# A hybrid HGRN2 / gMLP / MLP block on eight cores: issue order, PSUM banks and weight loads re-arranged in the mixer, at the start and at the end

### What is the reference?

```python
h = rmsnorm(x, norm_mix)                       # D_MODEL 2048, 2048 tokens, batch 4
q, f_pre, inp, g, u, v, gate_a, gate_b = split(h @ w_in)
f = lb + (1 - lb) * sigmoid(f_pre);  k = 1 - f
o = hgrn2_scan(silu(q), k, inp, log(f))        # 8 heads of 128 x 128 state, decay per key
o = rmsnorm(o, hgrn_norm) * silu(g)            # per head
y_a = o @ w_a_out
u = gelu(u);  v = layernorm(gelu(v))
y_b = (u * spatial(v, w_spatial, b_spatial)) @ w_b_out    # 8 heads, chunks of 128 positions
x = x + (sigmoid(gate_a) * y_a + sigmoid(gate_b) * y_b) @ w_o
x = x + square(relu(rmsnorm(x) @ w_ff1)) @ w_ff2          # D_FF 8192, in four quarters
x = x + sigmoid(rmsnorm(x) @ w_ple_gate) * (p @ w_ple_proj)
return rmsnorm(x, norm_final)
```

### What does the change do?

- Recurrence: the first half of a head's scores moves from right behind the transposes, at the end of a round, to the head of the next round, one group of matmuls later; `kv` of the second half moves behind the next group.
- Banks: the spatial products of heads 2 to 7 take banks 4 to 7 in turn, and `bt` takes one of the banks of the large groups. The bias row goes to another buffer and is read in as soon as the last scan is done.
- The layer norm of v is parted: its statistics (`vst`) stand ahead of the spatial products in the list, the scaling (`vn`) behind them.
- Merge: all four gate groups of tile 0 and all four of tile 1 are issued around the second half of the spatial products, and only then the branch products of tiles 0 and 1. Tile 1 has gate buffers of its own. x is read in again after the merge of tile 1.
- Start: the first weight pieces wait for chunks of the input (the second for chunk 1, the third for chunk 4, the fourth for chunk 8, the fifth and sixth for chunk 12 and 13), and the sums of squares of the second half move from GpSimd to VectorE.
- End: VectorE issues a tile's gate product just ahead of its sum, no longer one tile ahead; the scaling of the first half is spread over tiles 19 to 30, ahead of each gated addition; the last half is stored tile by tile.

```diff
--- before
+++ after
@@ -127,8 +127,9 @@
             if 0 <= a < NH:
-                out += [[("spre", a), ("attn", a, 1)], [("kv", a, 0), ("kv", a, 1)], [("intra", a, 0), ("intra", a, 1)],
-                        [("inter", a, 0), ("inter", a, 1), ("sqo", a)], [("on", a)], [], [], []][k]
+                out += [[("attn", a, 0), ("spre", a)], [("attn", a, 1), ("kv", a, 0)],
+                        [("kv", a, 1), ("intra", a, 0), ("intra", a, 1)], [("inter", a, 0), ("inter", a, 1), ("sqo", a)],
+                        [("on", a)], [], [], []][k]
             if k == 4:
@@ -141,7 +142,7 @@
             if 0 <= b < NH:
-                out += [[], [], [], [], [], [], [("tk", b)], [("tkp", b), ("attn", b, 0)]][k]
+                out += [[], [], [], [], [], [], [("tk", b)], [("tkp", b)]][k]
             if X < NH:
@@ -150,13 +151,16 @@
                 out.append(("v", *values[g]))
+                if g == 1:
+                    out.append(("wmask", 0))
+                if g in (5, 6):
+                    out.append(("bt", g - 5))
+                if g and values[g - 1][1]:
+                    out.append(("vst", values[g - 1][0]))
+                out += [("sp", h, 0) for h in {9: (0,), 10: (1,), 12: (2,), 13: (3, 4), 14: (5, 6), 15: (7,)}.get(g, ())]
                 if g and values[g - 1][1]:
                     out.append(("vn", values[g - 1][0]))
-                if g == 1:
-                    out.append(("wmask", 0))
-                if g in (6, 7):
-                    out.append(("bt", g - 6))
-                out += [("sp", h, 0) for h in {9: (0,), 10: (1,), 12: (2,), 13: (3, 4), 14: (5, 6), 15: (7,)}.get(g, ())]
+    out.append(("vst", 7))
     out.append(("vn", 7))
@@ -265,18 +269,19 @@
-    BT = rxf(6144)
+    BT = ACC
...
-    TMPA = [RX[:, 14336 + i * 512:14336 + (i + 1) * 512] for i in range(4)]
+    TMPA = [[RX[:, at + i * 512:at + (i + 1) * 512] for i in range(4)] for at in (14336, 7168)]
...
+    FINISH = {19 + k: range(k * 4 // 3, (k + 1) * 4 // 3) for k in range(12)}
@@ -289,12 +294,14 @@
         for st in ORDER:
-            if st[0] in ("V", "fp", "f", "q", "g", "v"):
+            if st[0] in ("V", "fp", "f", "q", "g", "v", "bt"):
                 out[st] = p % 4
                 p += 1
-            elif st[0] in ("tkp", "tk", "spre", "attn", "kv", "sp", "bt"):
+            elif st[0] in ("tkp", "tk", "spre", "attn", "kv") or st[0] == "sp" and st[1] < 2:
                 out[st] = 4 + small % 2
                 small += 1
+            elif st[0] == "sp":
+                out[st] = 4 + st[1] % 4
             elif st[0] == "on":
...
@@ -534,22 +541,26 @@
         gate(0, 0, 1)
+        gate(0, 1, 0)
+        gate(0, 1, 1)
         for h in range(4):
             spatial(h, 1, (1, 3, 5, 7)[h])
-        gate(0, 1, 0)
+        e.wait_ge(*loaded("mg", 1))
+        gate(1, 0, 0)
+        gate(1, 0, 1)
         for h in range(4, 8):
             spatial(h, 1, (1, 3, 5, 7)[h - 4])
-        gate(0, 1, 1)
-        e.wait_ge(*loaded("mab", 0))
+        gate(1, 1, 0)
+        gate(1, 1, 1)
         e.wait_ge(*DVE.after("oz", 7, 1))
-        branch(0, 0, 0)
-        e.wait_ge(*DVE.after("spm", 7, 0))
-        branch(0, 0, 1)
-        branch(0, 1, 0)
-        e.wait_ge(*DVE.after("spm", 7, 1))
-        branch(0, 1, 1)
-        merged(0)
-        for n in range(1, 16):
+        for n in range(2):
+            e.wait_ge(*loaded("mab", n))
+            for hf in range(2):
+                branch(n, hf, 0)
+                e.wait_ge(*DVE.after("spm", 7, hf))
+                branch(n, hf, 1)
+            merged(n)
+        for n in range(2, 16):
             e.wait_ge(*loaded("mg", n))
...
@@ -790,9 +801,9 @@
                     e.wait_ge(*PE.after("g" + name, n, hf))
-                    if n:
-                        e.wait_ge(*DVE.after("m", n - 1, hf))
-                    e.activation(out=TMPA[2 * g + k], in_=PS[b0 + 2 * k][:, :], func=AF.Sigmoid).then_inc(
+                    if n >= 2:
+                        e.wait_ge(*DVE.after("m", 0 if n == 2 else n - 1, hf))
+                    e.activation(out=TMPA[n == 1][2 * g + k], in_=PS[b0 + 2 * k][:, :], func=AF.Sigmoid).then_inc(
                         *ACT.on("sg" + name, n, hf))
@@ -832,12 +843,10 @@
 
-        sigmoid(0)
         for hf in range(2):
...
                 t = 16 * hf + n
-                if t < 31:
-                    sigmoid(t + 1)
+                sigmoid(t)
                 e.wait_ge(*DVE.after("xadd", "pg", n, hf))
@@ -879,9 +888,11 @@
                             op0=ALU.mult).then_inc(*DVE.on("raw", c))
-            if c >= 2:
-                accumulate("x", c - 1, 0)
-        accumulate("x", 15, 0)
+            for hf in range(2):
+                if c >= 2:
+                    accumulate("x", c - 1, hf)
+        for hf in range(2):
+            accumulate("x", 15, hf)
 
...
@@ -1138,12 +1152,16 @@
         rstd(("f2", 3))
-        gate(0)
         for t in range(32):
...
             gt = GT[t % 2]
-            if t < 31:
-                gate(t + 1)
+            gate(t)
+            if n >= 2:
+                accumulate("pg", n - 1, hf)
+            elif t == 16:
+                accumulate("pg", 15, 0)
+            for c in FINISH.get(t, ()):
+                finish(c, 0)
             e.wait_ge(*ACT.after("gts", n, hf))
@@ -1152,28 +1170,12 @@
                 *DVE.on("xadd", "pg", n, hf))
-            if n >= 2:
-                accumulate("pg", n - 1, hf)
-            elif t >= 16 and n == 0:
-                accumulate("pg", 15, 0)
-            if t >= 20:
-                finish(t - 20, 0)
-            if t >= 28:
-                finish(t - 16, 0)
         accumulate("pg", 15, 1)
...
     def pool_program(e):
-        def accumulate_x(n):
-
-            e.wait_ge(*ACT.after("sq", "x", n, 1))
-            if n >= 2:
-                e.wait_ge(*POOL.after("acc", "x", n - 1, 1))
-            e.tensor_tensor(out=SQ[1] if n == 15 else ACC[:, 512:1024], in0=ACC[:, 512:1024], in1=SQ[1], op=ALU.add).then_inc(
-                *POOL.on("acc", "x", n, 1))
-
         def load(j):
@@ -1182,15 +1184,14 @@
             cols = slice((p % 2) * 2048, (p % 2 + 1) * 2048)
+            if p:
+                e.wait_ge(*XL[piece_of((0, 1, 4, 8)[p])].after("x"))
             e.dma_start(out=WS[p // 2][:, cols], in_=wb_d[p // 2][:, cols]).then_inc(*UL[p].on("w"))
-        for n in range(1, 11):
-            accumulate_x(n)
+        e.wait_ge(*XL[piece_of(13)].after("x"))
         for p in range(2):
...
         load(3)
-        for n in range(11, 16):
-            accumulate_x(n)
         for j in range(4, 8):
...
@@ -1241,20 +1242,21 @@
             e.dma_start(out=XT[:, 2 * i:2 * i + 2, :], in_=xpv[:, 2 * i:2 * i + 2, :]).then_inc(*XPL[i].on("x"))
-        e.wait_ge(*DVE.after("kt", 7))
+        e.wait_ge(*DVE.after("scanm", 7))
         e.dma_start(out=BT, in_=bass.AP(bsp_d.tensor, 0, [[0, 128], [1, 1024]])).then_inc(*BSPL.on("bsp"))
-        e.wait_ge(*DVE.after("spm", 7, 1))
+        e.wait_ge(*DVE.after("m", 1, 1))
         for g, (c0, c1) in enumerate([(0, 4), (4, 8), (8, 11), (11, 14), (14, 16)]):
...
         ov = out_d.rearrange("(c p) t -> p c t", p=128)
-        for hf in range(2):
-            for g in range(8):
-                e.wait_ge(*DVE.after("fin", 2 * g + 1, hf))
-                e.dma_start(out=ov[:, 2 * g:2 * g + 2, half(hf)], in_=XT[:, 2 * g:2 * g + 2, half(hf)]).then_inc(
-                    *OUTL.on("out", hf, g))
-        e.wait_ge(*OUTL.after("out", 1, 7))
+        for g in range(8):
+            e.wait_ge(*DVE.after("fin", 2 * g + 1, 0))
+            e.dma_start(out=ov[:, 2 * g:2 * g + 2, half(0)], in_=XT[:, 2 * g:2 * g + 2, half(0)]).then_inc(*OUTL.on("out", 0, g))
+        for c in range(16):
+            e.wait_ge(*DVE.after("fin", c, 1))
+            e.dma_start(out=ov[:, c, half(1)], in_=XT[:, c, half(1)]).then_inc(*OUTL.on("out", 1, c))
+        e.wait_ge(*OUTL.after("out", 1, 15))
 
```

More of the change, by code:

```diff
@@ L348, in total @@
                 take(at + hf)
-                e.wait_ge(*(POOL if tag == "x" and hf else DVE).after("acc", tag, 15, hf))
+                e.wait_ge(*DVE.after("acc", tag, 15, hf))
                 e.matmul(PS[at + hf][:, :], ONESB, SQ[hf], start=True, stop=True).then_inc(*PE.on("total", tag, hf))
@@ L401, in pe_program @@
                 grp, i = st[1], st[2]
-                if grp == 2 and i == 1:
+                if grp == 2 and i == 2:
                     total("xp", 6)
@@ L632, in square @@
                 if n >= 2:
-                    e.wait_ge(*(POOL if tag == "x" and hf else DVE).after("acc", tag, n - 1, hf))
+                    e.wait_ge(*DVE.after("acc", tag, n - 1, hf))
                 elif tag in LAST_TOTAL:
@@ L1039, in dve_program @@
                 DVE.also(*st)
-            elif kind == "vn":
+            elif kind == "vst":
                 i = st[1]
@@ L1049, in dve_program @@
                 e.bn_aggr(out=sv[:, 16:18], in_=sv[:, 0:12]).then_inc(*DVE.on("vstat", i))
```

(7 more changed lines are left out.)

### What did one profiled run look like?

How to read it: one execution, slowest core, us unless ns; L and a number is a source line. 1 busy time by engine, 2 the same in 40 slices (tenths; PEclk the granted TensorE clock), 3 DMA queues, 4 the chain that set the end, 5 groups by cost and what they waited for, 6 DMA issues and landing times.

```text
span 2025.1 us, 25256 instructions; the slowest of 8 cores (2021.2 to 2025.1 us)
## 1 busy us (share of the span) xinstructions
PE 1942.8 (96%) x9300; PEld 890.7 (44%) x9300; DVE 690.7 (34%) x1027; ACT 573.1 (28%) x887; POOL 127.4 (6%) x247
## 2 busy tenths in 40 slices
PE   5999989998899999999999999999999999999994
PEld 2444444444444444444444444444444444444442
DVE  5761364355632221223322121222122121233677
ACT  3453554463211111123432003300231013333332
POOL 3100011111100000000000000000000000000000
PEclk9999999999999999999999999999999999999997
DMA  8853232432384444373433433433433434563304
GB/s 219 151 165 52 43 60 46 63 57 43 63 208 79 78 73 84 65 135 71 83 73 73 84 73 74 83 72 74 83 71 75 83 72 84 104 113 75 63 11 156
DMA packets 32694, 174.03 MB, mean 86 GB/s; under 512 B 3008, under 2 KB 3136, under 8 KB 17728
## 3 DMA queue, kind: packets, MB, share of 16 engines
q0 software_dynamic: 21440, 138.16, 38.5%
q1 hardware_dynamic: 11136, 34.26, 5.4%
HBM read 302.17 MB, written 8.39 MB: 153 GB/s over the span
## 4 chain that ended last, share of the span: by engine, by line
PE 87%; DVE 6%; issue 3%; ACT 2%; DMA 1%; POOL 0%; DVEq 0%; SPq 0%; ACTq 0%; POOLq 0%
PE ps L584 49%; PE ps L342 24%; PE ps L609 5%; PE ps L421 4%; PE ps L444 2%; PE ps L378 1%; DMA RX<-xT 1%; DVE RC L871 1%; DVE RX L1127 1%; DVE RX L998 0%; DVE RX L993 0%; DVE RP L880 0%; ACT L725 0%; DVE RC L1047 0%; DVE RX L978 0%
## 5 line engine op out<-in xcount | busy, mean ns | idle before, releaser
L584 PE MATMUL ps<-RH,RW 128*128 128x512 bf16 x2048 | 442.8, 379 | 0.0
L342 PE MATMUL ps<-RH,RW 128*128 128x512 bf16 x1792 | 404.7, 380 | 0.0
L584 PE MATMUL ps<-RP,RW 128*128 128x512 bf16 x1536 | 332.0, 379 | 0.0
L584 PEld LDWEIGHTS ps<-RH,RW 128*128 128x128 bf16 x2048 | 200.4, 98 | 241.6
L342 PEld LDWEIGHTS ps<-RH,RW 128*128 128x128 bf16 x1792 | 174.6, 98 | 206.0 <-issue 2.5
L1100 DVE TENSOR_TENSOR RX<-RX,ps 128x512 f32<-128x512 f32 x160 | 110.0, 687 | 406.6 <-PE ps L584 406.6
L584 PEld LDWEIGHTS ps<-RP,RW 128*128 128x128 bf16 x1536 | 150.3, 98 | 181.2
L584 PE MATMUL ps<-RQ,RW 128*128 128x512 bf16 x1024 | 221.3, 379 | 0.0
L821 ACT ACTIVATE ps<-ps 128x512 f32<-128x512 f32 x128 | 74.5, 582 | 502.8 <-PE ps L584 502.8
L1118 DVE TENSOR_TENSOR ps<-ps,RC 128x512 f32<-128x512 f32 x128 | 89.6, 700 | 353.2 <-ACT ps L821 353.2
L1181 POOL DMA_DIRECT2D RW<-wb x135 | 71.9, 534 | 1613.0 <-PE ps L584 924.5
(11 more groups left out here) (144 smaller groups left out, 1328.4 us busy)
## 6 DMA issues: line engine op xcount, KB each, us to landing
RW<-wb POOLq DMA_DIRECT2D x111, 1024.0 KB, 8.9
RW<-wb POOLq DMA_DIRECT2D x30, 512.0 KB, 12.3
RX<-xT SPq DMA_DIRECT2D x8, 1024.0 KB, 28.8
RX<-xpT SPq DMA_DIRECT2D x8, 1024.0 KB, 18.2
outT<-RX SPq DMA_DIRECT2D x16, 512.0 KB, 4.9
RX<-xT SPq DMA_DIRECT2D x2, 2048.0 KB, 19.7
RX<-xT SPq DMA_DIRECT2D x2, 1536.0 KB, 40.2
RP<-wb POOLq DMA_DIRECT2D x3, 1024.0 KB, 15.0
```

The lines of the kernel that those rows point to most:

```text
L342: ins = e.matmul(out, w3[:, c, cs], src[:, c, ts], start=c == 0, stop=c == kc - 1)
L584: ins = e.matmul(PS[b + hf][:, :], w3[:, c, (n % 2) * 128:(n % 2 + 1) * 128], src[:, c, half(hf)], start=c == 0, stop=c == 15)
```

### How long did it take before?

| | before |
|---|---|
| time, median of 3 runs (lowest to highest) | 2027.17 us (2026.8 to 2028.26) |
| the profiled execution: its time; span of its slowest core | 2026.71 us; 2025.1 us |
| TensorE busy (PE) | 1942.8 us, 96% |
| VectorE (DVE), ScalarE (ACT), GpSimd (POOL) busy | 690.7, 573.1, 127.4 us |
| the chain that ended last: PE, DVE, ACT, DMA | 87%, 6%, 2%, 1% |

### What happened to the run time?

The edit saved 1.3% of the run time.

| | before | after |
|---|---|---|
| time, median of 4 runs (lowest to highest) | 2027.6 us (2026.8 to 2028.3) | 2001.0 us (2000.0 to 2001.7) |
| ratio, with its 95% interval | | 0.9869 (0.9852 to 0.9886) |
| spans of the eight cores in the profiled execution | 2021.2 to 2025.1 us | 1994.1 to 2000.1 us |
| TensorE busy on the slowest core | 1942.8 us | 1938.5 us |

What follows compares the result with a forecast made beforehand. TensorE, busy 1943 of 2025 us, bounds the kernel, so only some 82 us of idle time can shrink. Start 7, mixers 26 and end 5 sum to 38 us, so 1989 us; predicted 1990 us, range 1982 to 2002.

Steps and rivals of the forecast that it cites:

- 13 us for it: Mixers: six waits of 2.2 us for the copy of the transposes, ahead of the first scores, all go, 13 us.
- the forecast's strongest case for a slower kernel: Eight heads wait 3 us each, tile 2 and reading x cost 15 us, start gains nothing: about 2030 us; slower 0.03.
- 5 us for this and other new waits: Merge: allowance against the gain for tile 2's late weights and the later second half of the state, 5 us.
- 7 us to holding the pieces back: Start: with weight pieces held back, chunks come steadily and the first u-tiles end 7 us sooner.
- VectorE's pace of 2.1 us a chunk: Start: VectorE's pace of about 2.1 us a chunk starts earlier once the input chunks come steadily.
- the wait of 6.7 us: Mixers: TensorE's wait behind the bias term goes, 6.7 us, as the row is read long before.
- the forecast's 26 us: Mixers: net gain, 31 us from waits and an estimated 4 us of clock, less 5 us for new waits.
- The waits of 3.9 and 3.1 us: Mixers: waits around the spatial products, to be covered by gates and by the other banks.
- 5 us forecast: End: 4 us from spreading the scaling and 1 us from smaller last stores.
- 4 us from spreading the scaling: End: VectorE works off a backlog from 1997.0 to 2005.8 us; spreading the scaling takes 4 us off.
- The 1 us for the smaller stores: End: smaller last stores give 1 us.

### Why was the forecast right in direction and too large in size?

**The main cause of the gain.** Moving the first half of each head's scores one group of matmuls later removes six waits of some 2.2 us, in which TensorE stood still until ScalarE had copied the transposed keys out of the PSUM bank that the scores need. One of the six in the kernel before, with the transposes, the copy and the scores:

```profile
415.19 0.55 PE L454 MATMUL ps<-RC,RX 128*128 128x128 bf16 x7
...
420.70 0.92 ACT L766 ACTIVATE RX<-ps 128x896 bf16<-128x896 bf16 x1
...
421.88 0.38 PE L471 MATMUL ps<-RX 128*128 128x128 bf16 x4 [2.23 <-ACT RX L766]
```

ScalarE comes to that copy 5.0 us after the transposes are done, as two activations over 1024 columns, a table load of 1.28 us and two activations over 512 columns stand ahead of it in its queue; one more group of sixteen matmuls (3.6 us) ahead of the scores covers the wait. With the scores alone put back, the waits were 13.1 us again and the kernel took 2015.5 us, 14.5 us more than the changed one, part of it a low clock that the kernel before did not have behind these waits on its slowest core. So about half of the 26.6 us comes from here. The forecast had 13 us for it and was right in mechanism and size. That later steps of a head might wait in turn, 3 us in each of eight heads, which was the forecast's strongest case for a slower kernel, did not come true: on the slowest core such waits come to 0.5 us in all, on no core to more than 1.8 us.

**The weights of tile 2: mis-sized, one of the two largest errors.** The forecast said that tile 2's weights can be asked for only when tile 0 is merged and that 7 us of branch products stand ahead of their use, and allowed 5 us for this and other new waits. The mechanism was right, but TensorE's program waits for both of tile 2's blocks (1.5 MB) ahead of its first gate group, not only for the one that was priced with 8.9 us. They took 15.0 us from request to use on the slowest core, so the wait was 8.6 us, and the sixteen matmuls behind it took 5.57 us and not 3.62: 10.6 us in place of 5. The gate block, all that these sixteen read, was there after 10.0 us; waiting for it alone would by an estimate from these times have left a wait of 3.7 us, which no run tried. With only the gate weights of the first two tiles given back behind their last gate group, the wait fell to at most 1.2 us and the kernel took 1990.1 us, 11 us less than the changed one. With x read again two tiles later the wait stayed at 5.5 to 7.9 us, so the sharing with that transfer is not the reason. And with the old order of the merge the kernel took 1992.6 and 1994.1 us: this part of the change, by itself, loses 7 to 8 us.

**The start: right sign, half the size, and credited to the wrong part.** The forecast said that TensorE waits 7.4 us for the third chunk because the input shares the transfers with four weight pieces asked for at once, and gave 7 us to holding the pieces back. The slowest core gained 3.7 us, the median core 5.7 us. With all pieces asked for at once, but the sums of squares still on VectorE, the median core keeps 4.1 of the 5.7 us and the whole kernel takes the same 2001.3 us. The larger part of the gain comes from GpSimd's leaving: VectorE's scaling of a chunk took 1.65 us beside GpSimd's additions and takes 0.75 us now. Two timeline lines of the kernel before show the 1.65 with GpSimd at work, and one of the changed kernel the 0.75:

```profile
40.43 1.24 POOL L1174 TENSOR_TENSOR RC<-RC 128x512 f32<-128x512 f32 x1 [0.93 <-ACT RC L638]
40.57 1.64 DVE L880 TENSOR_SCALAR RP<-RX,RC 128x1024 bf16<-128x1024 f32 x1
```

```profile
36.05 0.75 DVE L889 TENSOR_SCALAR RP<-RX,RC 128x1024 bf16<-128x1024 f32 x1
```

The forecast took VectorE's pace of 2.1 us a chunk as fixed; it became 1.87 us with both sums on it. Holding the pieces back did what it was meant to for the input, whose third chunk VectorE scaled from 15.9 us on and not from 23.6. But the pieces that are asked for one by one came too late instead, in use 10.7 and 11.0 us after the request, which cost 6.4 us of waits and 3 us of low clock on the slowest core.

**The wait behind the bias term: the cause was read wrongly.** The forecast took the wait of 6.7 us for one on the bias row and let all of it go. In the kernel before the row had landed at 484.0 us (asked for at 480.6, 3.4 us on the way), but the scores needed the bank that the bias term held, and VectorE emptied it only at 493.2 us. It did not wait for the row: it worked through two layer norms, with GpSimd's reciprocal root inside each, before it came to the bias. VectorE's lines, with one of GpSimd's (L1062 is the bias):

```profile
486.29 1.28 DVE L1047 BATCH_NORM_STATS2 RC<-RP 128x6 f32<-128x512 f32 x2
487.67 0.21 DVE L1049 BATCH_NORM_AGGREGATE RC<-RC 128x2 f32<-128x12 f32 x1
...
488.36 0.57 POOL L1216 TENSOR_TENSOR RC<-RC 128x1 f32<-128x1 f32 x1
489.04 0.81 DVE L1051 TENSOR_SCALAR RP<-RP,RC 128x1024 bf16<-128x1024 f32 x1 [1.16 <-POOL RC L1216]
...
493.21 1.12 DVE L1062 SCALAR_TENSOR_TENSOR RX<-ps,RC,RX 128x128 f32<-128x128 f32 x4
```

In the changed kernel the bias is out of the way, but two such layer norms (the scalings at 471.7 and 475.2 us) still stand ahead of the last head's masks, as parting them leaves them together wherever no spatial product lies between:

```profile
472.46 1.28 DVE L1058 BATCH_NORM_STATS2 RC<-RX 128x6 f32<-128x512 f32 x2
473.84 0.21 DVE L1060 BATCH_NORM_AGGREGATE RC<-RC 128x2 f32<-128x12 f32 x1
475.19 0.81 DVE L1065 TENSOR_SCALAR RP<-RX,RC 128x1024 bf16<-128x1024 f32 x1 [1.14 <-POOL RC L1217]
475.92 0.68 DVE L1032 TENSOR_TENSOR RX<-ps,RC 64x512 bf16<-64x512 f32 x1
476.62 0.43 DVE L1034 TENSOR_TENSOR RX<-ps,RC 64x256 bf16<-64x256 f32 x1
```

So 4.5 of the 6.7 us stayed, on every core, and with 2.55 us of low clock behind them (6.17 us for sixteen matmuls, 5.77 before). With the new wait for tile 2's weights this is the other large error in the forecast's 26 us. The cause is read from the two traces; no run took it apart.

**The spatial products.** The waits of 3.9 and 3.1 us were forecast to go and went; 0.9 us is left. With the merge in its old order, but the parted layer norm and the other banks in place, 2.6 us of them are back (3.4 us on half of the cores), so more than half of the cover came from the banks and the layer norm and the rest from the extra gates.

**The end: 5 us forecast, 0.7 us found.** The forecast expected 4 us from spreading the scaling of the first half, as if its bunching had made VectorE late. It had not. This last stage has 32 tiles, sixteen for each half of the tokens. In the kernel before the gated addition of a tile ends 6.4 us (6.2 to 6.7) after the start of that tile's two-matmul product, from the second tile to the last but one, whether VectorE has no scaling, one or two to do beside it: the order sets this lag, in which VectorE first takes the gate product of the next tile, for which TensorE needs one more group. The new order cuts the lag to 3.5 us from the sixth tile on. Then ScalarE's work for the first half's norm (two table loads and two activations, 4 us) comes between, and VectorE waits 4.13 us for its gate (L1167 is the second product, L1171 the addition):

```profile
1927.80 0.69 DVE L1167 TENSOR_TENSOR RP<-RP,ps 128x512 f32<-128x512 f32 x1 [4.13 <-ACT RP L844]
1928.66 0.69 DVE L1171 TENSOR_TENSOR RX<-RX,RP 128x512 f32<-128x512 f32 x1 [0.17 <-DVE RP L1167]
```

The product of this tile had started at 1922.04 us, so its addition ends 7.3 us behind it; that of the tile before ended 3.5 us behind its product at 1918.15 us. VectorE does not catch up, for the spread scaling fills every tile that is left: VectorE's round of gate product, sum, scaling, second product and addition takes 3.77 us with one scaling and 4.43 us with two, 3.99 us on average over tiles 19 to 30, against 3.89 us of matmuls a tile. So the lag grows to 8.3 us. With the old order put back the stretch from the last product to the last row sum took 8.76 us against 9.35 us, and the kernel 1999.97 us in one run, which is no gain in the order either way. Whether the new order pays with ScalarE's work for the norm in another place, or with fewer scalings ahead of the last tile, no run tried. The 1 us for the smaller stores was about right in size, with 0.4 us of their own and 0.9 us that the order gives behind the row sum.

**The sum.** Of the 20.6 us gained between the u-tiles and the output projection 16.7 us are waits, and TensorE's busy time fell by 4.0 us (788.3 to 784.3 us) for the same matmuls. Some 2 us of that are low clock behind fewer waits. The rest agrees with an estimate from the rows: sixteen matmuls in a stream take 3.62 us but the next group starts 3.45 us after them, so a stream that is broken off costs 0.17 us more than its wait, and 19 waits became 4. That 26 us came as near as 20.6 is in part luck: the wait for tile 2's weights and the one that stayed ahead of the last scores took some 12 us more than the forecast had for them, clock included, and 4.3 us of waits that the forecast had not listed went too. The spread among the cores of the changed kernel (1994.1 to 2000.1 us) goes with two transfers: the slowest core began the later u-tiles 3.1 us after the fastest and waited 3.4 us longer for tile 2's weights.

### What carries over to other kernels?

Before moving work ahead to cover one wait, write down when every buffer that this work holds is given back, and what the next user needs in full: here two tiles begun early took away the time in which the third tile's two blocks used to land, and giving back each block behind its own last use, not behind the last use of the pair, turned a loss of 7 to 8 us against the old order of the merge (1992.6 and 1994.1 us) into a gain of 2.5 to 4 us (1990.1 us). A releaser's name in a wait is only the last link: look at what that engine was doing just before. When an engine ends a stage late, ask whether its load or the order of its work makes it late: an even lag over all tiles is order, and spreading work takes nothing from it.

### What did the runs show of the hardware?

- VectorE's scaling of 128x1024 from float32 to bfloat16 took 0.75 us alone and 1.65 us beside a GpSimd addition that itself took about 1.24 us: to take the additions from GpSimd onto VectorE made VectorE's own round shorter, from 2.16 to 1.87 us a chunk. The Trainium skill, "SBUF — State Buffer", section "SBUF: two separate sides", says that the two engines share a pair of ports as an exclusive lock, which a VectorE instruction takes in a 2-port mode (or, against a GpSimd instruction that reads SBUF, with two inputs there), and that the one that comes second is blocked for the whole instruction of the first. The trace agrees: the addition runs from 40.43 to 41.67 us, and the scaling, begun at 40.57, ends at 42.21 us, behind it.
- The first weight piece landed at 11.2 to 12.5 us with three more behind it in the queue, and at 11.5 to 12.5 us with none: holding the others back did not bring it sooner.
- Two weight blocks (1.5 MB in the buffer, twice that read as float32) took 11.4 to 15.0 us from request to use in the changed kernel, and 11.8 to 14.2 us with no reading of x beside them. The Trainium skill, "DMA: Bandwidth & Descriptors", section "Anatomy of one DMA — SWDGE (gpsimd) path", gives 2.0 us plus the bytes over 436 GB/s for a transfer; by the 3.1 MB read, taken as one transfer, an estimate from that page is 9.2 us, less than all that was measured here, where all eight cores load at the same time.
- Behind the last row sum the DMA engines set the end: in the changed kernel they are busy from 1986 to 1998 us (their mean busy share is 0.99 to 1.09 by the profile), while VectorE is done with its last scaling at 1995.0 us.
- The granted clock did not follow the length of a wait alone. On the slowest core of the kernel before, six waits of 1.9 to 2.5 us were each followed by sixteen matmuls in 3.62 us. With the scores put back, on the slowest core, the sixteen took 3.62 us after waits of 1.65 and 2.23 us, and 5.05 to 5.30 us after waits of 2.16, 2.23, 2.23 and 2.58 us. In the changed kernel they took 6.17 us after 4.46 us and 5.57 us after 8.62 us.
